# Hybrid mixer and expert kernel: later state outputs in each mixer step, earlier forgetting gates, and the angle table split between GpSimd and VectorE

### Which function is being tuned?

```python
def _hybrid_mixer(hn, w_in, b_forget, b_gate, w_att_branch, ...):
    proj = hn @ w_in
    q, k, v, f, u, gate = jnp.split(proj, SPLIT_IDX, axis=-1)
    log_f = jax.nn.log_sigmoid((f + b_forget).astype(jnp.float32))
    att = _forgetting_attention(q, k, v, log_f)     # logit[t,s] += sum of log_f over s < j <= t; causal softmax; 8 heads x 64
    branch_att = att @ w_att_branch
    y = _s5_scan(u, ...)          # x_t = abar * x_(t-1) + bbar u_t, complex, 32 groups x 64 states; y = Re(C x) + D u
    z = jax.nn.gelu(y, approximate=False)
    branch_ssm = (z @ w_glu_val) * jax.nn.sigmoid(z @ w_glu_gate)
    g = jax.nn.sigmoid(gate + b_gate).reshape(B, L, 2, D)
    return (g[:, :, 0] * branch_att + g[:, :, 1] * branch_ssm) @ w_out

def reference(x, ...):
    h = h + _hybrid_mixer(_rmsnorm(h, mix_norm_g), ...)
    h = h + _peer(_rmsnorm(h, ffn_norm_g), w_query, sub_keys, expert_u, expert_v)   # product-key top-16 experts
    return _rmsnorm(h, out_norm_g)[:, N_META:N_META + S, :]
```

### Which lines change?

In each mixer step the two products for the state outputs move on TensorE from behind the first gate part to behind the third, after the transposed probabilities and their product with the values; ScalarE evacuates them in the same new order. The product for the forgetting gates moves ahead of keys and queries, and its exponential and logarithm stand between the second and third evacuation of keys. The table of angles is made by one function called twice, for state tiles 0 to 7 on GpSimd and for 8 to 15 on VectorE, where it stands between the shift of the gates and their cumulative sum. GpSimd waits for VectorE's half before it reads it for the carry.

```diff
--- before.py
+++ after.py
@@ -100,6 +100,7 @@
 ROWS_BEFORE_LOOP, ROWS_PER_STEP, ROWS_PER_MERGE, ROWS_BEFORE_QUERY = 6, 2, 1, 24
 EARLY = ROWS_BEFORE_LOOP + NT * ROWS_PER_STEP + DC * ROWS_PER_MERGE + ROWS_BEFORE_QUERY
 LATE = ROWS - EARLY
+FIRST_DVE_CHUNK = 8
 AHEAD = 9
 
 
@@ -123,7 +124,8 @@
 
     order = [(("hn", i), None) for i in range(3)] + [(("u", 0, c), None) for c in range(SC)]
     order += [(("hn", i), None) for i in range(3, TT + 1)] + [(("B", a), None) for a in range(2)]
-    order += [((kind, 0, c), None) for kind in "kq" for c in range(AC)] + [(("f", 0), None), (("vm", 0), None), (("v", 0), None)]
+    order += [(("f", 0), None)] + [((kind, 0, c), None) for kind in "kq" for c in range(AC)]
+    order += [(("vm", 0), None), (("v", 0), None)]
     for hf in range(2):
         if hf:
             order += [((kind, 1, c), None) for kind in "kq" for c in range(AC)] + [(("v", 1), None)]
@@ -134,8 +136,8 @@
             if i < NT:
                 order += [(("S",) + heads[hf][i], "turn")]
             if i >= 1:
-                order += [(("y", hf, i - 1), (3, 1)), (("PT",) + heads[hf][i - 1], "turn"),
-                          (("O",) + heads[hf][i - 1], "turn"), (("gate", hf, i - 1), (3, 0))]
+                order += [(("PT",) + heads[hf][i - 1], "turn"), (("O",) + heads[hf][i - 1], "turn"),
+                          (("y", hf, i - 1), (3, 1)), (("gate", hf, i - 1), (3, 0))]
             if i + 1 < NT:
                 order += [(("bu_re", hf, i + 1), (2, 0)), (("bu_im", hf, i + 1), (2, 1))]
         for c in range(DC):
@@ -319,7 +321,8 @@
         root_ready, hn_ready = sem("root_ready"), sem("hn_ready")
         dt_ready, mag_ready, adt_ready, angle_ready, sincos_ready = (
             sem("dt_ready"), sem("mag_ready"), sem("adt_ready"), sem("angle_ready"), sem("sincos_ready"))
-        table_ready, turn_ready = sem("table_ready"), sem("turn_ready")
+        table_begun, table_ready, table_rest_ready = sem("table_begun"), sem("table_ready"), sem("table_rest_ready")
+        turn_ready = sem("turn_ready")
         bd_ready, skip_added = sem("bd_ready"), sem("skip_added")
         f_shifted, f_logged, ncum_ready = sem("f_shifted"), sem("f_logged"), sem("ncum_ready")
         y_real_ready, state_ready, z_ready = sem("y_real_ready"), sem("state_ready"), sem("z_ready")
@@ -406,6 +409,41 @@
             if n >= len(slots):
                 sp.wait_ge(*loads[n - len(slots)][2])
             sp.dma_start(slots[s][:, 0:src.shape[1]], src).then_inc(landed[s], 16)
+
+        def double_table(eng, chain, first, end, scratch):
+
+            one = lambda k: small[:, k, first:end]
+            ec, es, t1, t2 = one(10), one(11), one(32), one(33)
+            turn = [(28, 29), (30, 31)]
+            n, lvl = 1, 0
+            while n < W0:
+                m = min(n, W0 - n)
+                re, im = turn[lvl % 2] if lvl else (10, 11)
+                re2, im2 = turn[(lvl + 1) % 2]
+                per = max(1, min(end - first, SLOT // m))
+                for a in range(first, end, per):
+                    b = min(a + per, end)
+                    tmp = scratch[:, 0:(b - a) * m].rearrange("p (a b) -> p a b", a=b - a)
+                    bc = small[:, re, a:b].unsqueeze(2).to_broadcast([P, b - a, m])
+                    bs = small[:, im, a:b].unsqueeze(2).to_broadcast([P, b - a, m])
+                    src_c, src_s = ecos[:, a:b, 0:m], esin[:, a:b, 0:m]
+                    dst_c, dst_s = ecos[:, a:b, n:n + m], esin[:, a:b, n:n + m]
+                    chain(eng.tensor_tensor(dst_c, src_c, bc, ALU.mult))
+                    chain(eng.tensor_tensor(tmp, src_s, bs, ALU.mult))
+                    chain(eng.tensor_tensor(dst_c, dst_c, tmp, ALU.subtract))
+                    chain(eng.tensor_tensor(dst_s, src_s, bc, ALU.mult))
+                    chain(eng.tensor_tensor(tmp, src_c, bs, ALU.mult))
+                    chain(eng.tensor_tensor(dst_s, dst_s, tmp, ALU.add))
+                if 2 * n < W0:
+                    chain(eng.tensor_tensor(t1, one(re), one(re), ALU.mult))
+                    chain(eng.tensor_tensor(t2, one(im), one(im), ALU.mult))
+                    chain(eng.tensor_tensor(one(re2), t1, t2, ALU.subtract))
+                    chain(eng.tensor_tensor(t1, one(re), one(im), ALU.mult))
+                    chain(eng.tensor_tensor(one(im2), t1, t1, ALU.add))
+                n *= 2
+                lvl += 1
+            assert n // 2 == W0 - META
+            return small[:, re, :], small[:, im, :]
 
         block = ctx.enter_context(nc.Block())
         expert_v_rows = expert_v.rearrange("a p n -> (a p) n")
@@ -543,41 +581,13 @@
             pool.memset(cd[:], 0.0).then_inc(consts_ready, 1)
 
             pool.memset(ecos[:, :, 0:1], 1.0)
-            chain(pool.memset(esin[:, :, 0:1], 0.0))
+            pool.memset(esin[:, :, 0:1], 0.0).then_inc(table_begun, 1)
+            pool.wait_ge(table_begun, 1)
             pool.wait_ge(sincos_ready, 1)
...
-            pool.memset(t1, 0.0).then_inc(table_ready, 1)
-
-            assert n // 2 == W0 - META
+            cn, sn = double_table(pool, chain, 0, FIRST_DVE_CHUNK, ptmp)
+            pool.memset(small[:, 32, 0:FIRST_DVE_CHUNK], 0.0).then_inc(table_ready, 1)
+
+            pool.wait_ge(table_rest_ready, 1)
             cm, sm = ecos[:, :, META], esin[:, :, META]
             pool.tensor_tensor(carry[:, 4, :], cn, cm, ALU.mult)
             chain(pool.tensor_tensor(carry[:, 5, :], sn, sm, ALU.mult))
@@ -794,11 +804,11 @@
                         logits(*heads[hf][i])
                     if i >= 1:
                         gate_part(hf, i - 1, 0)
+                        turn_prob(*heads[hf][i - 1])
+                        gate_part(hf, i - 1, 1)
+                        times_v(*heads[hf][i - 1])
+                        gate_part(hf, i - 1, 2)
                         c_times_x(hf, i - 1)
-                        gate_part(hf, i - 1, 1)
-                        turn_prob(*heads[hf][i - 1])
-                        gate_part(hf, i - 1, 2)
-                        times_v(*heads[hf][i - 1])
                         gate_part(hf, i - 1, 3)
                     if i + 1 < NT:
                         b_times_u(hf, i + 1)
@@ -848,9 +858,6 @@
                     mm = pe.transpose(pair(("B", a))[:, q * P:(q + 1) * P],
                                       bd[:, a, 4 * q:4 * q + 4, :].rearrange("p a b -> p (a b)"), ident[:])
                 mm.then_inc(full_sem(("B", a)), 1)
-            for kind in "kq":
-                for c in range(AC):
-                    inputs(kind, 0, c)
             pe.wait_ge(loaded, 16 * SMALL_LOADS)
             for i in range(3, TT + 1):
                 drained(pe, ("hn", i))
@@ -860,6 +867,9 @@
                     mm = pe.matmul(pair(("f", 0))[0:HEADS, dst:dst + hi - lo], wf[:, c, :], hnT[:, c, lo:hi],
                                    start=(c == 0), stop=(c == DC - 1))
             mm.then_inc(full_sem(("f", 0)), 1)
+            for kind in "kq":
+                for c in range(AC):
+                    inputs(kind, 0, c)
             value_rows(0)
 
             for a in range(2):
@@ -1048,9 +1058,6 @@
                             filled(ac, ("bu_im", hf, i))
                             set_b_chunk(i + 4)
                     if i >= 1:
-                        name, q, c = ("y", hf, i - 1), 32 * ((i - 1) % 4), (i - 1) // 4
-                        filled(ac, name)
-                        ac.activation(zT[q:q + 32, c, :], pair(name)[q:q + 32, 0:HALF], ACT.Copy).then_inc(free_sem(name), 1)
                         j, h = heads[hf][i - 1]
                         name = ("PT", j, h)
                         filled(ac, name)
@@ -1062,6 +1069,9 @@
                         filled(ac, name)
                         ac.activation(attT[b:b + 64, h // 2, (j % 2) * P:(j % 2 + 1) * P], pair(name)[b:b + 64, 0:P],
                                       ACT.Copy).then_inc(free_sem(name), 1)
+                        name, q, c = ("y", hf, i - 1), 32 * ((i - 1) % 4), (i - 1) // 4
+                        filled(ac, name)
+                        ac.activation(zT[q:q + 32, c, :], pair(name)[q:q + 32, 0:HALF], ACT.Copy).then_inc(free_sem(name), 1)
                         if hf and i == 1:
                             ac.wait_ge(merged_ready, DC)
                         evac(("gate", hf, i - 1), gates[:, i - 1, :], (0, HALF))
@@ -1127,13 +1137,15 @@
             ac.wait_ge(bd_ready, 1)
             for a in range(2):
                 evac(("B", a), bT[:, a].rearrange("p q s -> p (q s)"), (0, 512))
-            for c in range(AC):
-                evac_k(0, c)
-            for c in range(AC):
-                evac_q(0, c)
+            evac_k(0, 0)
+            evac_k(0, 1)
             ac.wait_ge(f_shifted, 1)
             chain(ac.activation(fgate[0:HEADS, 1, :], fgate[0:HEADS, 1, :], ACT.Exp))
             ac.activation(fgate[0:HEADS, 1, :], fgate[0:HEADS, 1, :], ACT.Ln, bias=1.0).then_inc(f_logged, 1)
```

(7 more changed lines are left out.)

### Where does the old version spend its time?

How to read it: one execution, slowest core, us unless ns; L and a number is a source line. 1 busy time by engine, 2 the same in 40 slices (tenths; PEclk the granted TensorE clock), 3 DMA queues, 4 the chain that set the end, 5 groups by cost and what they waited for, 6 DMA issues and landing times.

```text
span 1776.7 us, 20535 instructions
## 1 busy us (share of the span) xinstructions
PE 1628.6 (92%) x6606; PEld 1162.4 (65%) x6606; DVE 1198.8 (67%) x2646; ACT 326.1 (18%) x751; POOL 916.9 (52%) x1129
## 2 busy tenths in 40 slices
PE   7979999997888888988789999999999999999996
PEld 6557785884677747877446666665666666666663
DVE  4366522686998358889876666666666666666676
ACT  3133231121332211258400000001000000000001
POOL 6955500486888146830364544554554544554442
PEclk9989999998999998999999999999999999999998
DMA  6312164446554787410499999999999999999997
GB/s 228 107 48 72 42 195 144 153 139 225 170 168 153 264 292 272 131 36 0 176 398 409 409 409 409 408 408 409 369 409 408 409 409 409 409 402 409 409 409 293
DMA packets 139100, 489.48 MB, mean 275 GB/s; under 512 B 16496, under 2 KB 17008, under 8 KB 138880
## 3 DMA queue, kind: packets, MB, share of 16 engines
q0 software_dynamic: 73728, 268.47, 39.2%
q1 hardware_dynamic: 65280, 219.85, 34.1%
HBM read 483.53 MB, written 4.72 MB: 275 GB/s over the span
## 4 chain that ended last, share of the span: by engine, by line
DMA 42%; POOL 20%; PE 16%; DVE 11%; issue 8%; ACT 2%; DVEq 0%; POOLq 0%; SPq 0%; ACTq 0%
DMA ring<-in_expert_v,chosen 25%; DMA ring<-in_expert_rows,chosen 16%; PE pair L689 10%; POOL ring L655 5%; DVE ring L1359 3%; DVE ring L1356 2%; PE pair L963 2%; POOL temp L603 2%; POOL gate_all L604 2%; PE pair L879 2%; POOL gate_all L600 2%; DVE temp L1569 1%; DMA gate_all<-in_w_gg 1%; POOL gate_all L605 1%; POOL gate_all L599 1%
## 5 line engine op out<-in xcount | busy, mean ns | idle before, releaser
L950 PE MATMUL pair<-temp,hnT 128*128 128x512 f32 x984 | 446.1, 596 | 22.1 <-DVE hnT L1235 17.7
L655 POOL DMA_INDIRECT ring<-in_expert_rows,chosen x256 | 278.4, 1087 | 358.3 <-DVE ring L1356 315.0
L1359 DVE SCALAR_TENSOR_TENSOR ring<-ring,chosen 128x1024 f32<-128x1024 f32 x256 | 328.9, 1285 | 156.4 <-DMA ring<-in_expert_v,chosen 154.7
L941 PE MATMUL pair<-hnT,temp 128*128 128x256 f32 x1904 | 430.4, 379 | 0.0
L941 PEld LDWEIGHTS pair<-hnT,temp 128*128 128x128 f32 x1904 | 361.8, 190 | 100.0 <-issue 56.4
L1356 DVE SCALAR_TENSOR_TENSOR ring<-ring 128x1024 f32<-128x1024 f32 x256 | 326.9, 1290 | 142.6 <-DMA ring<-in_expert_rows,chosen 142.2
L655 POOL DMA_INDIRECT ring<-in_expert_v,chosen x256 | 265.9, 1039 | 254.9 <-DVE ring L1359 231.6
L950 PEld LDWEIGHTS pair<-temp,hnT 128*128 128x128 f32 x984 | 185.2, 190 | 216.1 <-issue 204.4
L1209 ACT ACTIVATE hnT<-pair 128x256 f32<-128x256 f32 x119 | 45.5, 384 | 800.1 <-PE pair L941 800.1
L689 PE MATMUL pair<-hnT,gate_all 128*128 128x256 f32 x656 | 148.5, 383 | 1.4 <-issue 1.4
L689 PEld LDWEIGHTS pair<-hnT,gate_all 128*128 128x128 f32 x656 | 124.1, 192 | 17.9 <-issue 1.7
(11 more groups left out here) (287 smaller groups left out, 2030.1 us busy)
## 6 DMA issues: line engine op xcount, KB each, us to landing
temp<-in_expert_v SPq DMA_DIRECT2D x128, 512.0 KB, 6.8
temp<-in_expert_u SPq DMA_DIRECT2D x119, 512.0 KB, 6.8
gate_all<-in_w_query SPq DMA_DIRECT2D x27, 512.0 KB, 3.5
ring<-in_w_g SPq DMA_DIRECT2D x16, 512.0 KB, 3.5
gate_all<-in_w_g SPq DMA_DIRECT2D x11, 512.0 KB, 3.8
gate_all<-in_expert_u SPq DMA_DIRECT2D x9, 512.0 KB, 3.5
ring<-in_w_u SPq DMA_DIRECT2D x8, 512.0 KB, 4.0
ring<-in_w_out SPq DMA_DIRECT2D x8, 512.0 KB, 4.7
```

The lines of the kernel that those rows point to most:

```text
L655: pool.indirect_dma_start(out=gathered[:, g % SLOTS, :], out_offset=None, in_=(expert_rows, expert_v_rows)[part], in_offset=bass.IndirectO ...
L941: mm = pe.matmul(u_out[n % 2], u_in[:, n % 2, c * P:(c + 1) * P], hnT[:, c, FIRST[1]:L], start=(c == 0), stop=(c == DC - 1))
L950: mm = pe.matmul(pairs[i][:, b * 512:(b + 1) * 512], weighed[n][:, i * P:(i + 1) * P], v_in[:, n % 2, b * 512:(b + 1) * 512], start=False, ...
L1359: dve.scalar_tensor_tensor(out=fin, in0=slot, scalar=wsel[:, at:at + 1], in1=fin, op0=ALU.mult, op1=ALU.add).then_inc(row_done, 1)
```

### What were the times without the change?

| | |
|---|---|
| median of three runs | 1781.14 us (1779.34 to 1784.6) |
| time of the profiled execution | 1778.59 us |
| its span | 1776.7 us |
| TensorE matmul busy | 1628.6 us (92%) |
| VectorE busy | 1198.8 us (67%) |
| GpSimd busy | 916.9 us (52%) |
| ScalarE busy | 326.1 us (18%) |
| first mixer loop, from its first product to the branch products | 92 to about 227 us |
| bytes moved | 489.48 MB, mean 275 GB/s; near 409 GB/s from about 890 us on |

### Did it help?

New time over old: 0.9892, so faster.

The changed kernel takes 1765.43 us (median of four runs, 1759.18 to 1767.28), the kernel before 1782.87 us in the same comparison: a ratio of 0.9892 with a 95% interval of 0.9859 to 0.9926. The profiled execution has a span of 1762.4 us against 1776.7 us.

The account below looks back on a forecast made before the run. The first loop's steady steps were to become bound by TensorE's own work, some 6.4 us, instead of the 7.3 us dependence loop. Savings 6 + 7 + 3 - 0.5, about 16 us, gave 1765 us, range 1757 to 1772.

Parts of the forecast that it names:

- Steady first loop: First mixer loop's steady steps: the move cuts the dependence loop from 7.3 to 6.2 us a step; 7 us saved.
- The step of 6.4 us: Steady first loop: TensorE's own work of some 6.4 us binds once the loop of dependences falls to 6.2 us.
- Start of the first loop: Start of the first mixer loop: split table, early gates and later first state output together save 6 us.
- The first held: Loop start: both half tables done near 75 us, gates' sum before the values are finished, first recurrence some 2.5 us earlier.
- The early product for the forgetting gates: Projections before the loop: the early gate product must wait for the last feature tiles, costing about 1 us.
- The second part: First steps of the first loop: TensorE, stopped by the first state output, gains 3 to 4 us with that output later.
- Second loop and what follows: Second mixer: steps stay near 9.4 us, only start and end give about 3 us; later drain costs 0.5 us.
- the later drain of the last output: Before the gelu: the last output is drained later, costing 0.5 us.
- The way to be slower that was named: VectorE's half table delays the loop start 10 us, later output holds GpSimd's single state buffer: 1788 us; slower 0.02.

### Why was the prediction right?

The time was forecast at 1765 us and came to 1765.43 us. The main mechanism was the one forecast, but one term of the sum, the earlier start of the loop, failed, and the others were too small; the errors nearly cancelled. The closeness to 0.4 us is luck: the four runs of the changed kernel spread over 8 us. In these parts the input products are TensorE's products with the inputs of the state space, the state outputs its products with the finished states, and the branch products what follows the first loop.

**What made the kernel faster is the later place of the state outputs on TensorE.** With that move alone the kernel took 1762.36 us against 1779.45 us (ratio 0.9916); with the split table and early gates alone it took 1782.37 us (ratio 1.002, interval 1.0007 to 1.0034). The times of the move alone and of the whole change, 1765.43 us against 1782.87 us in its own comparison (ratio 0.9892), are too close to rank; in their traces the branch products begin at 215.25 us with the move alone and at 217.88 us with the whole change, against 227.81 us before. The mechanism is the one forecast: TensorE ran its products in program order in every trace, and the output of a step, placed early, waited for GpSimd to finish the state, with the next input products queued behind it. From output to next input products it was 4.12 us and is 1.73; two steps took 14.60 us and take 13.06. The waits of TensorE for GpSimd's states between 90 and 200 us fell from 11.2 us to 0.5.

**Steady first loop: forecast 7 us, measured 7.85.** From the third input products to the branch products it took 114.37 us before (113.44 to 227.81) and 106.52 after (111.36 to 217.88). TensorE's own work binds now, as forecast: it is busy for 103.0 of these 106.5 us, where it was for 103.4 of 114.4. Of the 7.85 us, 5.71 lie between the third and the 16th input products and 2.14 behind the 16th. The step of 6.4 us that was forecast was too short, and the rows before did not give it: busy for 99.36 of 109 us in steps of 7.3 us makes 6.65 us of work. Measured were 6.62 us a step from the third input products to the ninth, where the logits are over 144 keys, and 7.21 us from there to the 16th, where they are over 272.

**Start of the first loop: forecast 6 us, measured 2.1. This step failed.** It had two parts. The first held that both half tables would be done near 75 us and the first recurrence would come 2.5 us earlier. GpSimd's half ended at 69.98 us, VectorE's at 91.08. The recurrence came later: GpSimd's first state began at 104.62 us instead of 101.56, and in the kernel with table and gates alone the third input products stood 3.34 us later than before. VectorE's half took 48.6 us, because each of its instructions that began while GpSimd ran one ended only with that one; with GpSimd's half left out the same instructions took 31.9 us. The gates' sum, behind them on VectorE, was ready at 97.4 us, and TensorE waited 7.72 us for it. With the whole table put back on GpSimd the first state began at 101.92 us and the kernel took 1760.81 us (ratio 0.9911). I had priced VectorE's instructions as if alone, though the trace before has the same effect: the first cast of the gates' sum to bfloat16, 8x528 elements, took 1.95 us there, beside the table, and takes 0.42 us in the changed kernel, where GpSimd has finished.

The Trainium skill, in "SBUF — State Buffer", section "SBUF: two separate sides", says that a VectorE instruction with two inputs in SBUF contends with a GpSimd instruction that reads SBUF, and that whichever comes first holds the pair for the whole instruction while the other fully blocks. The traces agree: 2.38 us instead of 0.17 for 128x8 elements, ending within 0.02 us of GpSimd's instruction.

The early product for the forgetting gates, ahead of keys and queries, cost the projections what was forecast: TensorE waited 0.90 us before it for the last feature tiles, against 1 us forecast.

The second part, 3 to 4 us from the move in the first steps, was too small: the time from the first to the third input products fell from 21.29 us to 16.14 with the move alone, 5.15 us. Two things make it up. The wait of the first state output for GpSimd fell from 3.84 us to 0.52. And TensorE's clock rose earlier: before, the granted clock fell a second time to its lower level, 1.2 GHz, during that wait and stayed there until about 112 us (0.50 from 108 to 112 us), and from that output to the next input products it took 6.95 us, against 4.12 us for the same work one step later at 2.4 GHz. I estimate 2.8 us from these two. With the move alone the clock was at 2.4 GHz from about 103 us on. With table and gates alone, where the wait of 3.6 us remained, the second fall came again (0.60 from 97 to 116 us); in the changed kernel it did not. No run separates the clock from the wait. The start as a whole, 2.1 us, hides a loss of some 3 us and a gain of some 5.

**Second loop and what follows: forecast 3 us less 0.5, measured 4.3** (a lead of 9.93 us at the first branch products, 14.22 at the output product of the second half). 2.2 us of it come from the steady steps: from the third to the 16th input products it took 121.22 us before and 119.06 after, 119.08 with the move alone and 121.72 with table and gates alone. So the forecast that steps stay as long missed by 0.17 us a step. In those stretches TensorE's waits changed their object more than their size: 14.8 us for GpSimd's states before, 15.0 us for ScalarE's evacuation of the probabilities after. The rest lies at the start of that loop (1.1 us), between its 16th input products and the output product (0.9 us), and between the loops (0.2 us). These parts are not settled: the start of the second loop was shorter by 1.3 us with table and gates alone too, and from the 16th input products to the output product it took 78.28 us before, 77.42 after, 78.57 with the move alone and 81.75 with table and gates alone; that stretch holds waits for weights. The 0.5 us that the later drain of the last output was to cost was not measured by itself; from the 16th input products of the first loop to the branch products it took 18.49 us before and 16.35 after, so nothing of it shows.

**The way to be slower that was named**, VectorE's half table ahead of the gates' sum holding up the loop, did occur, at 5.5 us for the first input products and 3 us for the first recurrence, not 10, and it did not make the kernel slower than before, because the later outputs won more. The second half of it, later outputs holding up the single state buffer, occurs once, at the start of the second loop, for 2.61 us on GpSimd, and not in the steady steps (L613 writes the state buffer, L755 is the last product of a state output):

```profile
429.85 0.72 POOL L613 TENSOR_TENSOR temp<-gate_all 128x256 f32<-128x256 f32 x1 [2.61 <-PE pair L755]
```

### What carries over to other kernels?

On an engine that executes in order, place the consumer of the longest chain of other engines last in the step, and price the move by the loop of dependences: output to next input, input to output, against the engine's own work; the larger of the two was the new step here. Before dividing a job between VectorE and GpSimd, price VectorE's instructions by rows in which the other engine runs at the same time, and count instructions as well as elements: a small one that began beside a long one took the long one's time here, 2.38 us instead of 0.17. Compare also when the two halves end: here GpSimd was done 21 us before VectorE. What stands behind such a job in program order pays for it, so ask which result is wanted first.

### What was not expected of the hardware?

Beside GpSimd's table instructions of 1.9 to 2.4 us, VectorE got about two instructions through for each of them, one in the gap and one that took its whole length, whether they had 8 or 64 elements a partition. The loss, 16.7 us (48.6 less 31.9), fell on the instructions of up to 128 elements a partition, 8.2 us of it on those of 8. The larger ones lost nothing, but they are no evidence that size protects: they ran after 70.2 us, when GpSimd had finished its half.

The gates' sum shows the effect from the other side: its ten instructions took from 73.03 to 91.94 us before, beside GpSimd's table, and from 91.13 to 97.40 us after, when GpSimd had finished.
